# Expert-input rounds of four in cycles of three, ten blocks of twelve turned by VectorE into PSUM

## The chip, the cores and the metric

The kernel runs on one core of one Trainium2 chip. The metric is the device time of the program in microseconds, the median of three runs. The engines are TensorE (PE, with its weight loads as PEld), VectorE (DVE), ScalarE (ACT), GpSimd (POOL) and SyncE (SP), which issues most of the DMAs.

## The reference

One layer on 256 tokens of width 1024: a token-mixing sublayer (neighbourhood attention and spatial gating, merged by gates), a layer norm, then product-key retrieval of single-neuron experts and a second layer norm. The change is in the expert part, which is this:

```python
def block(xt):
    q = (xt @ wq).reshape(PEER_BLOCK, PEER_HEADS, PEER_KEY_DIM)
    ...
    vals, pos = lax.top_k(cand, PEER_TOPK)
    ...
    ids = e1 * PEER_N_KEYS + e2
    g = jax.nn.softmax(vals, axis=-1)
    a = jnp.einsum('td,thkd->thk', xt, u_tab[ids])
    hid = (jax.nn.gelu(a.astype(jnp.float32)) * g).astype(xt.dtype)
    return jnp.einsum('thk,thkd->td', hid, v_tab[ids])
```

There are 8 heads with 16 experts each, out of 16,384 experts.

## The kernel before

The kernel gathers nothing. It computes `gelu(u_tab @ x)` for all 16,384 experts in 128 blocks of 128 experts, keeps it in the SBUF tile `H`, and multiplies it by a table of weights that is zero but for the chosen experts. The table `expert_weights` lies in DRAM; GpSimd adds the weights into it with 256 indirect DMAs (L510), 128 for each half of the tokens, and counts them in the semaphores `scattered0` and `scattered1`.

An expert block needs its 128 x 1024 rows of `u_tab` with the model dimension on the partitions, in two parts: `uT_hi` (rounded by ScalarE) and `uT_lo` (the rest, subtracted by VectorE). `expert_inputs` (L1406) then makes 8 x 3 matmuls of 256 columns into a PSUM bank, and ScalarE writes the gelu to `H` (L684).

The blocks come in this order on TensorE:

- 44 blocks (`NPRE`) while VectorE picks the experts. All are transposed by TensorE, alternately into PSUM banks 6, 7 and 2, 3, and their matmuls go to banks 0 and 1. The gelu of the last one reads bank 1.
- 84 blocks, the main loop: 21 rounds of four slots (`main_four`), with matmuls into banks 4 and 5. Slot 0 of each round is transposed by TensorE, eight instructions at L1302 into banks 6 and 7, after the matmuls of slot 1 of the round before. Slots 1 to 3 are turned by VectorE with one 32 x 32 stream transpose (L1060) from `u_raw` to the SBUF tile `uT_raw`, which shares its place with `uT_lo`. For such slots SyncE loads the rows in "squares", four DMAs of 128 KB (L353), so that the 32 x 32 transposes add up to a whole one. Slot 0 is one plain DMA of 512 KB.
- 24 "fills" (L1448): small output matmuls of one token half, for which `scattered0` is enough. SyncE loads `g_fill` and `v_raw` for them.
- the outputs of 128 blocks (L1462), which need `scattered1`, the table's rows `g_in`, and `v_hi` and `v_lo`. SyncE waits for `scattered1` between the second and the third of four `v_raw` loads, and issues four `g_in` loads there.
- the last layer norm and the stores.

Each engine works in the order in which its code stands, and loops are loops on the chip. VectorE's order in a round that begins at block n is: turn n+1, subtract n, turn n+2, subtract n+1, turn n+3, subtract n+2, subtract n+3. A turn of block m waits for the load and for `a_done` m-3, which is the end of the matmuls of block m-4, because `uT_raw` lies over `uT_lo`. ScalarE's order is: round block n+2, gelu of block n, round n+3, gelu of n+1, and so on, always two blocks ahead. `a_done` counts blocks whose matmuls are done, `act_done` those whose gelu is done, `u_turned` turned blocks, `u_read` blocks transposed by TensorE, `uT_hi_done` and `uT_lo_done` the two parts.

## Time and profile before

| what | us |
| --- | --- |
| median of three runs | 1054.69 |
| the three runs | 1054.55, 1054.69, 1058.62 |
| the profiled execution | 1058.16 |
| its span in the trace | 1056.3 |
| TensorE busy | 1031.3 |
| VectorE busy | 842.8 |
| ScalarE busy | 456.8 |
| GpSimd busy | 450.2 |
| main loop, 84 blocks | about 417 to 679.04 |
| fills | 679.04 to 723.26 |
| outputs | from 727.97 |

The span runs from the first to the last instruction of one execution. Busy times of the engines overlap. In the rows below, "us, us" are a start from the span's start and a duration; a bracket at the end of a row is how long the engine stood idle before it, and who released it. Matmuls are pipelined, so the starts of successive ones lie closer than their durations.

### The profile page before, as it was taken

The numbers are of one execution on the slowest core, as the hardware profiler recorded it, in microseconds if no ns is written. First come the engines' busy times: TensorE is split into PE (matmuls) and PEld (weight loads), VectorE is DVE, ScalarE is ACT, GpSimd is POOL, SyncE is SP. The second block draws the span as 40 slices with busy tenths as digits, with TensorE's granted clock in tenths as the row PEclk, the third lists the DMA queues.
The fourth block names the chain that finished last, engine by engine and source line by source line (L and its number), as shares of the span: only waits on it lengthen the run. The fifth ranks groups of instructions, "written<-read, shape, count | busy, mean of one in ns | idle before, by whom it ended". The sixth has DMA issues, their size and how long they took to land.

```text
span 1056.3 us, 20475 instructions
## 1 busy us (share of the span) xinstructions
PE 1031.3 (98%) x6739; PEld 926.0 (88%) x6739; DVE 842.8 (80%) x1578; ACT 456.8 (43%) x658; POOL 450.2 (43%) x332
## 2 busy tenths in 40 slices
PE   8999999999999999999999999997999999999996
PEld 7878898899999999999999999834888888888885
DVE  4475457787999999988888888414999999999887
ACT  4374534444443434444444444202445454444442
POOL 3910000038888888888888888872000000000000
PEclk9999999999999999999999999998999999999998
DMA  9875679644766668887778787698888889988772
GB/s 315 249 277 192 230 263 315 218 139 84 144 139 142 138 136 170 192 171 161 175 169 173 167 171 167 145 321 279 271 270 271 264 270 270 269 268 270 240 242 100
DMA packets 155252, 223.06 MB, mean 211 GB/s; under 512 B 48592, under 2 KB 101136, under 8 KB 155216
## 3 DMA queue, kind: packets, MB, share of 16 engines
q1 hardware_dynamic: 117776, 221.17, 66.6%
q0 software_dynamic: 37440, 1.43, 10.3%
q8 instruction: 20, 0.33, 0.1%
q14 instruction: 16, 0.13, 0.0%
HBM read 204.59 MB, written 17.96 MB: 211 GB/s over the span
## 4 chain that ended last, share of the span: by engine, by line
PE 45%; POOL 38%; issue 8%; DVE 4%; DMA 2%; ACT 1%; SPq 0%; POOLq 0%; DVEq 0%; ACTq 0%
POOL expert_weights L510 38%; PE ps L1462 29%; PE ps L1365 14%; DVE w_lo L992 1%; DMA expert_weights<-gw,cell 1%; DMA w_raw<-in_w_in_dram 1%; PE ps L1254 1%; ACT w_hi L633 1%; PE ps L1232 1%; DMA v_raw<-in_peer_v_dram 0%; DVE small L754 0%; PE ps L1242 0%; DVE v_lo L1098 0%; DVE xres L1154 0%; DVE xres L1140 0%
## 5 line engine op out<-in xcount | busy, mean ns | idle before, releaser
L510 POOL DMA_INDIRECT expert_weights<-gw,cell x256 | 412.3, 1611 | 251.3 <-DVE gw L979 168.5
L1406 PE MATMUL ps<-act_hi,uT_hi 128*128 128x256 f32 x1024 | 294.9, 288 | 0.0
L1406 PE MATMUL ps<-act_hi,uT_lo 128*128 128x256 f32 x1024 | 289.9, 283 | 0.0
L1406 PE MATMUL ps<-act_lo,uT_hi 128*128 128x256 f32 x1024 | 289.7, 283 | 0.0
L719 ACT ACTIVATE v_hi<-v_raw 128x512 fp32r<-128x512 f32 x256 | 147.7, 624 | 210.3 <-PE ps L1462 160.9
L1406 PEld LDWEIGHTS ps<-act_lo,uT_hi 128*128 128x128 f32 x1024 | 196.6, 192 | 0.0
L1406 PEld LDWEIGHTS ps<-act_hi,uT_hi 128*128 128x128 f32 x1024 | 196.6, 192 | 0.0
L1406 PEld LDWEIGHTS ps<-act_hi,uT_lo 128*128 128x128 f32 x1024 | 196.3, 192 | 0.0
L1098 DVE TENSOR_TENSOR v_lo<-v_raw,v_hi 128x512 fp32r<-128x512 f32 x256 | 164.9, 686 | 17.8 <-ACT v_hi L719 17.7
L1462 PE MATMUL ps<-v_hi,hid_hi 128*128 128x512 f32 x464 | 144.8, 392 | 6.0 <-DVE hid_lo L1115 6.0
L1060 DVE STREAM_TRANSPOSE uT_raw<-u_raw 128x1024 f32<-128x1024 f32 x63 | 136.5, 2167 | 13.6 <-PE ps L1406 13.5
L1462 PE MATMUL ps<-v_hi,hid_lo 128*128 128x512 f32 x464 | 144.5, 391 | 0.0
L1462 PE MATMUL ps<-v_lo,hid_hi 128*128 128x512 f32 x464 | 144.2, 391 | 0.0
L684 ACT ACTIVATE H<-ps 128x256 f32 (+1 forms) x128 | 49.1, 384 | 206.4 <-PE ps L1406 204.9
L992 DVE TENSOR_TENSOR w_lo<-w_raw,w_hi 128x2048 fp32r<-128x2048 f32 (+1 forms) x34 | 78.7, 2313 | 52.8 <-ACT w_hi L633 52.8
L1462 PEld LDWEIGHTS ps<-v_hi,hid_hi 128*128 128x128 f32 x464 | 87.4, 189 | 25.8 <-DVE hid_lo L1115 7.8
L1462 PEld LDWEIGHTS ps<-v_hi,hid_lo 128*128 128x128 f32 x464 | 87.7, 189 | 18.4
L1462 PEld LDWEIGHTS ps<-v_lo,hid_hi 128*128 128x128 f32 x464 | 87.7, 189 | 18.3
L1365 PE MATMUL ps<-act_hi,w_hi 128*128 128x256 f32 x320 | 92.6, 290 | 3.8 <-DVE act_lo L1035 1.8
L1365 PE MATMUL ps<-act_hi,w_lo 128*128 128x256 f32 x320 | 91.2, 285 | 0.0
L1365 PE MATMUL ps<-act_lo,w_hi 128*128 128x256 f32 x320 | 91.2, 285 | 0.0
L1065 DVE TENSOR_TENSOR uT_lo<-uT_raw,uT_hi 128x1024 fp32r<-128x1024 f32 x63 | 75.8, 1204 | 14.7 <-ACT uT_hi L689 14.7
(171 smaller groups left out, 1436.2 us busy)
## 6 DMA issues: line engine op xcount, KB each, us to landing
v_raw<-in_peer_v_dram SPq DMA_DIRECT2D x152, 512.0 KB, 4.5
u_raw<-in_peer_u_dram SPq DMA_DIRECT2D x65, 512.0 KB
u_raw<-in_peer_u_dram SPq DMA_DIRECT2D x252, 128.0 KB
w_raw<-in_w_in_dram SPq DMA_DIRECT2D x8, 2048.0 KB, 8.9
expert_weights<-zeros SPq DMA_DIRECT2D x16, 1024.0 KB, 11.9
g_in<-expert_weights SPq DMA_DIRECT2D x104, 128.0 KB, 3.6
w_raw<-in_peer_wq_dram SPq DMA_DIRECT2D x4, 2048.0 KB, 10.4
w_raw<-in_w_out_dram SPq DMA_DIRECT2D x2, 2048.0 KB, 9.7
```

What stands on the lines that cost most here:

```text
L510: pool.indirect_dma_start(out=table_cells, out_offset=bass.IndirectOffsetOnAxis(ap=cell[:, t, k:k + 1], axis=0), in_=gw[:, t, k:k + 1], in ...
L633: act.activation(w_hi[:, hc % 2, k0:KW], half_source(hc)[:, k0:KW], ACT.Copy).then_inc(s["w_hi_done"], 1)
L684: act.activation(H[:, bass.ds(b * T, T)], ps[:, bank, 0:T], ACT.Gelu_apprx_tanh) \
L719: act.activation(v_hi[:, k, d * 512:(d + 1) * 512], v_raw[:, k, d * 512:(d + 1) * 512], ACT.Copy).then_inc(s["v_hi_done"], 1)
L992: dve.tensor_tensor(w_lo[:, hc % 2, k0:KW], half_source(hc)[:, k0:KW], w_hi[:, hc % 2, k0:KW].bitcast(F32), ALU.subtract).then_inc(s["w_lo ...
L1060: dve.transpose(uT_raw[:, slot].rearrange("p k (c i) -> p c k i", c=NQ), u_raw[:, slot, :].rearrange("p (c j k) -> p c k j", c=NQ, k=KD)). ...
L1065: dve.tensor_tensor(uT_lo[:, slot].rearrange("p a b -> p (a b)"), uT_raw[:, slot].rearrange("p a b -> p (a b)"), uT_hi[:, slot].rearrange( ...
L1098: dve.tensor_tensor(v_lo[:, slot, d * 512:(d + 1) * 512], v_raw[:, slot, d * 512:(d + 1) * 512], v_hi[:, slot, d * 512:(d + 1) * 512].bitc ...
L1232: ins = pe.matmul(ps[:, 4, b * T:(b + 1) * T], qT[p0:p0 + DH, h // 2, b * P:(b + 1) * P], kT[p0:p0 + DH, h // 2, :], start=True, stop=True)
L1365: ins = pe.matmul(dst, l, r, start=opens, stop=(hc == hcs[-1] and k == KW - 1 and part == 2), skip_group_check=True)
L1406: ins = pe.matmul(ps[:, bank, 0:T], (uT_hi, uT_hi, uT_lo)[part][:, slot, k, :], (act_hi, act_lo, act_hi)[part][:, k, :], start=(k == 0 and ...
L1462: ins = pe.matmul(ps[:, 2 * t + d, :], h, v[:, k, d * 512:(d + 1) * 512], start=(opens and part == 0), stop=(closes and part == 2), skip_g ...
```

## The change

Three rounds form a cycle, and there are seven cycles. In a cycle VectorE turns slots 1 to 3 of all three rounds and also slot 0 of the third, ten blocks of twelve; TensorE transposes the slot 0 of the first two rounds. `uT_raw` is gone: the turn writes a pair of PSUM banks, 2 and 3 or 0 and 1 in turn for slots 1 to 3, and 6 and 7 for slot 0 (`turned_into`). ScalarE and VectorE then read both parts' source from PSUM, so that `rest_uT` serves for all blocks. A turn no longer waits for `a_done`. It waits until the subtraction that last read the same pair is done (`uT_lo_done`), and for slot 2 of a cycle's first round, whose pair is banks 0 and 1 that the gelus of the first 44 blocks read, also for `act_done` n-2. SyncE loads slot 0 of a cycle's third round in squares. The loops of SyncE, ScalarE, VectorE and TensorE now hold a cycle of twelve blocks in place of a round of four.

```diff
--- before.py
+++ after.py
@@ -37,6 +37,10 @@
 NPRE = 44
 GROUP = 4
 ROUNDS = (NB - NPRE) // GROUP
+CYCLE = 3
+CYCLES = ROUNDS // CYCLE
+TURNS = (3, 3, 4)
+TURNED = (0, 3, 7)
 BODY = 4
 AHEAD = 2
 FILLS = 24
@@ -201,7 +205,6 @@
     u_raw = sb("u_raw", [P, 4, D], 153 * K1)
     uT_hi = sb("uT_hi", [P, 4, KD, P], 169 * K1, F32R)
     uT_lo = sb("uT_lo", [P, 4, KD, P], 185 * K1, F32R)
-    uT_raw = sb("uT_raw", [P, 4, KD, P], 185 * K1)
     cell = sb("cell", [P, TB, SLOTS], 201 * K1, U32)
     gw = sb("gw", [P, TB, SLOTS], 202 * K1)
     zeros = sb("zeros", [P, ZEROS], 205 * K1)
@@ -242,6 +245,10 @@
     def block_of(n):
 
         return NB - NPRE // 2 + n if n < NPRE // 2 else n - NPRE // 2
+
+    def turned_into(r, slot):
+
+        return 6 if slot == 0 else (2, 0)[(r + slot + 1) % 2]
 
     def acc(j):
 
@@ -381,18 +388,29 @@
         sp.wait_ge(s["u_read"], NPRE)
         for k in range(1, GROUP):
             load_u_squares(block_of(NPRE + k), k)
-        with sp.Fori(0, ROUNDS - 1) as i:
-            sp.wait_ge(s["u_read"], i + (NPRE + 1))
-            load_u(GROUP * i + block_of(NPRE + GROUP), 0)
+        def next_round(j, r):
+
+            b = CYCLE * GROUP * j + block_of(NPRE + GROUP * (r + 1))
+            if r < 2:
+                sp.wait_ge(s["u_read"], 2 * j + (NPRE + r + 1))
+            else:
+                sp.wait_ge(s["u_turned"], sum(TURNS) * j + TURNED[2])
+            (load_u_squares if r == 1 else load_u)(b, 0)
             for k in range(1, GROUP):
-                sp.wait_ge(s["u_turned"], (GROUP - 1) * i + k)
-                load_u_squares(GROUP * i + block_of(NPRE + GROUP + k), k)
+                sp.wait_ge(s["u_turned"], sum(TURNS) * j + (TURNED[r] + k))
+                load_u_squares(b + k, k)
+
+        with sp.Fori(0, CYCLES - 1) as j:
+            for r in range(CYCLE):
+                next_round(j, r)
+        for r in range(CYCLE - 1):
+            next_round(CYCLES - 1, r)
 
         sp.wait_ge(s["scattered0"], 16 * SLOTS)
-        sp.wait_ge(s["u_read"], NPRE + ROUNDS)
+        sp.wait_ge(s["u_turned"], sum(TURNS) * (CYCLES - 1) + TURNED[2])
         load_fill(0)
         for k in range(1, GROUP):
-            sp.wait_ge(s["u_turned"], (GROUP - 1) * (ROUNDS - 1) + k)
+            sp.wait_ge(s["u_turned"], sum(TURNS) * (CYCLES - 1) + TURNED[2] + k)
             load_fill(k)
         for f in range(GROUP, FILLS):
             sp.wait_ge(s["fill_done"], f - GROUP + 1)
@@ -684,10 +702,11 @@
             act.activation(H[:, bass.ds(b * T, T)], ps[:, bank, 0:T], ACT.Gelu_apprx_tanh) \
                 .then_inc(s["act_done"], 1)
 
-        def round_turned(turned, slot):
+        def round_turned(turned, banks, slot):
             act.wait_ge(s["u_turned"], turned)
             act.activation(uT_hi[:, slot].rearrange("p a b -> p (a b)"),
-                           uT_raw[:, slot].rearrange("p a b -> p (a b)"), ACT.Copy).then_inc(s["uT_hi_done"], 1)
+                           ps[:, banks:banks + 2, :].rearrange("p a b -> p (a b)"),
+                           ACT.Copy).then_inc(s["uT_hi_done"], 1)
 
         for n in range(NPRE):
             if n + 2 <= NPRE:
@@ -696,21 +715,24 @@
                     if after == n + 2:
                         route_exp(batch)
             else:
-                round_turned(1, 1)
+                round_turned(1, turned_into(0, 1), 1)
             gelu(n, n % 2, block_of(n))
 
-        def main_step(i, k, tail):
-
+        def main_step(j, r, k, tail):
+
+            turned = sum(TURNS) * j + TURNED[r]
             if k < 2:
-                round_turned((GROUP - 1) * i + (k + 2), k + 2)
+                round_turned(turned + (k + 2), turned_into(r, k + 2), k + 2)
             elif not tail:
-                if k == 2:
-                    round_uT(i + (NPRE + 1), 6, uT_hi[:, 0])
+                if k == 3:
+                    round_turned(sum(TURNS) * j + (sum(TURNS) + 1 if r == 2 else TURNED[r + 1] + 1),
+                                 turned_into((r + 1) % CYCLE, 1), 1)
+                elif r == 1:
+                    round_turned(sum(TURNS) * j + TURNED[2], turned_into(r, 0), 0)
                 else:
-                    round_turned((GROUP - 1) * i + GROUP, 1)
-            else:
-                pass
-            gelu(GROUP * i + (NPRE + k), 4 + k % 2, GROUP * i + block_of(NPRE + k))
+                    round_uT(2 * j + (NPRE + (r + 2) // 2), 6, uT_hi[:, 0])
+            n = GROUP * r + NPRE + k
+            gelu(CYCLE * GROUP * j + n, 4 + k % 2, CYCLE * GROUP * j + block_of(n))
 
         def round_v(m, k, landed):
 
@@ -720,11 +742,13 @@
                                ACT.Copy).then_inc(s["v_hi_done"], 1)
 
         act.wait_ge(s["route_done"], len(BATCHES))
-        with act.Fori(0, ROUNDS - 1) as i:
+        with act.Fori(0, CYCLES - 1) as j:
+            for r in range(CYCLE):
+                for k in range(GROUP):
+                    main_step(j, r, k, False)
+        for r in range(CYCLE):
             for k in range(GROUP):
-                main_step(i, k, False)
-        for k in range(GROUP):
-            main_step(ROUNDS - 1, k, True)
+                main_step(CYCLES - 1, r, k, r == CYCLE - 1)
 
         for k in range(BODY):
             round_v(k, k, 16 * (FILLS // GROUP) + 16)
@@ -1052,31 +1076,30 @@
                 spent = pre_split(spent, PICK_COST[n % 3])
             spent = route(batch, spent)
 
-        def turn(n, slot, landed):
-
+        def turn(n, r, slot, landed):
+
+            banks = turned_into(r, slot)
             dve.wait_ge(s[f"u_in{slot}"], landed)
-
-            dve.wait_ge(s["a_done"], n - 3)
-            dve.transpose(uT_raw[:, slot].rearrange("p k (c i) -> p c k i", c=NQ),
+            dve.wait_ge(s["uT_lo_done"], n - (1 if slot == 3 or (r, slot) == (0, 1) else 3 if slot == 0 else 2))
+            if (r, slot) == (0, 2):
+
+                dve.wait_ge(s["act_done"], n - 2)
+            dve.transpose(free(ps[:, banks, :], (Q, NQ), (P, KD), (1, Q)),
                           u_raw[:, slot, :].rearrange("p (c j k) -> p c k j", c=NQ, k=KD)).then_inc(s["u_turned"], 1)
 
-        def rest_turned(n, slot):
-            dve.wait_ge(s["uT_hi_done"], n + 1)
-            dve.tensor_tensor(uT_lo[:, slot].rearrange("p a b -> p (a b)"),
-                              uT_raw[:, slot].rearrange("p a b -> p (a b)"),
-                              uT_hi[:, slot].rearrange("p a b -> p (a b)").bitcast(F32), ALU.subtract) \
-                .then_inc(s["uT_lo_done"], 1)
-
-        with dve.Fori(0, ROUNDS) as i:
-            n = GROUP * i + NPRE
-            for k in range(1, GROUP):
-                before = 8 * NPRE if k == 1 else 0
-                turn(n + k, k, 16 * NQ * i + (before + 16 * NQ))
-                if k == 1:
-                    rest_uT(n, 6, 0)
-                else:
-                    rest_turned(n + (k - 1), k - 1)
-            rest_turned(n + (GROUP - 1), GROUP - 1)
+        with dve.Fori(0, CYCLES) as j:
+            for r in range(CYCLE):
+                n = CYCLE * GROUP * j + (NPRE + GROUP * r)
+                for k in range(1, GROUP):
+                    before = 8 * NPRE if k == 1 else 0
+                    turn(n + k, r, k, 16 * NQ * CYCLE * j + (before + 16 * NQ * (r + 1)))
+                    if k == 1 and r < 2:
+                        rest_uT(n, 6, 0)
+                    else:
+                        rest_uT(n + (k - 1), turned_into(r, k - 1), k - 1)
+                if r == 1:
+                    turn(n + GROUP, 2, 0, (2 + NQ) * 16 * j + (8 * NPRE + (2 + NQ) * 16))
+                rest_uT(n + (GROUP - 1), turned_into(r, GROUP - 1), GROUP - 1)
 
         def fill_hidden(b, place, landed):
 
@@ -1425,19 +1448,22 @@
             pre_four(i, False, False)
         pre_four(NPRE // 4 - 1, False, True)
 
-        def main_four(i, last):
+        def main_four(j, r, last):
 
             for k in range(GROUP):
-                n = GROUP * i + (NPRE + k)
+                n = CYCLE * GROUP * j + (NPRE + GROUP * r + k)
                 pe.wait_ge(s["uT_lo_done"], n + 1)
                 pe.wait_ge(s["act_done"], n - 1)
                 expert_inputs(k, 4 + k % 2)
-                if k == 1 and not last:
-                    transpose_u(16 * i + (8 * NPRE + 32), 0, 6)
-
-        with pe.Fori(0, ROUNDS - 1) as i:
-            main_four(i, False)
-        main_four(ROUNDS - 1, True)
+                if k == 1 and r != 1 and not last:
+                    landed = 2 * 16 if r == 0 else (2 + NQ) * 16 + 16
+                    transpose_u((2 + NQ) * 16 * j + (8 * NPRE + landed), 0, 6)
+
+        with pe.Fori(0, CYCLES - 1) as j:
+            for r in range(CYCLE):
+                main_four(j, r, False)
+        for r in range(CYCLE):
+            main_four(CYCLES - 1, r, r == CYCLE - 1)
 
         def fill(i, opens=False):
```

VectorE at the start of its main loop, before. `STREAM_TRANSPOSE` is the turn, `TENSOR_TENSOR` the subtraction that gives `uT_lo`:

```order
L1060 STREAM_TRANSPOSE uT_raw<-u_raw 128x4x8x32 [waits a_done]
L907 REGISTER_ALU
L908 TENSOR_TENSOR uT_lo<-ps,uT_hi 128x1024 [waits uT_hi_done]
L1057 REGISTER_ALU
L1059 REGISTER_ALU [waits u_in2]
L1060 STREAM_TRANSPOSE uT_raw<-u_raw 128x4x8x32 [waits a_done]
L1064 REGISTER_ALU
L1065 TENSOR_TENSOR uT_lo<-uT_raw,uT_hi 128x1024 [waits uT_hi_done]
```

The same place now, the first round of a cycle, slots 1 to 3:

```order
L1087 STREAM_TRANSPOSE ps<-u_raw 128x4x8x32 [waits uT_lo_done]
L931 REGISTER_ALU
L932 TENSOR_TENSOR uT_lo<-ps,uT_hi 128x1024 [waits uT_hi_done]
L1082 REGISTER_ALU
L1087 STREAM_TRANSPOSE ps<-u_raw 128x4x8x32 [waits act_done,uT_lo_done,u_in2]
L931 REGISTER_ALU
L932 TENSOR_TENSOR uT_lo<-ps,uT_hi 128x1024 [waits uT_hi_done]
L1087 STREAM_TRANSPOSE ps<-u_raw 128x4x8x32 [waits uT_lo_done,u_in3]
```

The turns write PSUM, the second one waits for a gelu as well, and the third for VectorE's own last subtraction.

VectorE at the end of a cycle's second round, now:

```order
L1087 STREAM_TRANSPOSE ps<-u_raw 128x4x8x32 [waits uT_lo_done,u_in3]
L931 REGISTER_ALU
L932 TENSOR_TENSOR uT_lo<-ps,uT_hi 128x1024 [waits uT_hi_done]
L1082 ISA
L1087 STREAM_TRANSPOSE ps<-u_raw 128x4x8x32 [waits uT_lo_done,u_in0]
L931 REGISTER_ALU
L932 TENSOR_TENSOR uT_lo<-ps,uT_hi 128x1024 [waits uT_hi_done]
```

Before, two subtractions stood together there at the end of every round; a fourth turn, of the next round's slot 0, has come between them.

TensorE between slots 1 and 2 of a round, before (the last of slot 1's 24 matmuls, the transposes, the first of slot 2's):

```order
L1406 MATMUL ps<-act_hi,uT_lo 128x256
L1300 ISA
L1302 MATMUL ps<-ident,u_raw 128x128 [waits u_in0]
L1302 MATMUL ps<-ident,u_raw 128x128 x7
L1432 REGISTER_ALU
L1406 MATMUL ps<-act_hi,uT_hi 128x256 [waits act_done,uT_lo_done]
```

The same place of a cycle's second round now:

```order
L1429 MATMUL ps<-act_lo,uT_hi 128x256
L1429 MATMUL ps<-act_hi,uT_lo 128x256
L1455 REGISTER_ALU
L1429 MATMUL ps<-act_hi,uT_hi 128x256 [waits act_done,uT_lo_done]
L1429 MATMUL ps<-act_lo,uT_hi 128x256
```

There the eight transposes are gone; in the first and the third round they still stand.

## Rows read from the trace of the kernel before

**Rows 1.** Page, part 4: the chain that ended last, shares by engine:

```profile
...
PE 45%; POOL 38%; issue 8%; DVE 4%; DMA 2%; ACT 1%; SPq 0%; POOLq 0%; DVEq 0%; ACTq 0%
...
```

**Rows 2.** The same chain around the seam, in time: start us, us, what:

```profile
...
720.13 4.43 DMA expert_weights<-gw,cell
...
726.61 4.40 DMA v_raw<-in_peer_v_dram
...
734.17 8.06 PE ps L1462 x34
```

**Rows 3.** GpSimd's line L510 in the whole span: duration ns min/median/max, first and last start:

```profile
...
L510 POOL DMA_INDIRECT expert_weights<-gw,cell x256: 1543/1545/3591, 226.6 to 720.1; - x128
...
```

**Rows 4.** Timeline of GpSimd in two stretches: start us, us, what, idle before:

```profile
...
504.83 1.55 POOL L510 DMA_INDIRECT expert_weights<-gw,cell  x1 [0.30 <-issue]
...
694.03 1.54 POOL L510 DMA_INDIRECT expert_weights<-gw,cell  x1 [0.30 <-issue]
...
```

**Rows 5.** Timeline of TensorE, fills and first outputs:

```profile
...
679.04 32.53 PE L1448 MATMUL ps<-v_raw,g_fill 128*128 128x512 f32 x72
...
719.59 3.67 PE L1448 MATMUL ps<-v_raw,g_fill 128*128 128x512 f32 x8 [0.47 <-DMA v_raw<-in_peer_v_dram]
727.97 1.22 PE L1462 MATMUL ps<-v_hi,hid_hi 128*128 128x512 f32 x2 [4.71 <-DVE hid_lo L1115]
...
732.40 0.94 PE L1462 MATMUL ps<-v_lo,hid_hi 128*128 128x512 f32 x2
...
```

**Rows 6.** Timeline of VectorE at the first output block:

```profile
...
726.70 0.42 DVE L1108 TENSOR_TENSOR g_in<-H,g_in 128x256 f32<-128x256 f32 x1 [0.50 <-DMA g_in<-expert_weights]
727.16 0.29 DVE L1113 CAST hid_hi<-g_in 128x256 fp32r<-128x256 f32 x1
...
```

**Rows 7.** Busy time by engine, most of the main loop: us, then busy (count) each:

```profile
...
425.00:670.00 245.00, 245.00 (x2054) 245.00 (x2053) 217.50 (x139) 107.98 (x158) 204.78 (x128) 1.00 0.81 172
...
```

**Rows 8.** Timeline of TensorE around one of its eight-transpose groups:

```profile
...
660.74 0.28 PE L1406 MATMUL ps<-act_hi,uT_lo 128*128 128x256 f32 x1
660.86 1.06 PE L1302 MATMUL ps<-ident,u_raw 128*128 128x128 f32 x8
661.68 0.36 PE L1406 MATMUL ps<-act_hi,uT_hi 128*128 128x256 f32 x1
...
```

**Rows 9.** Timeline of VectorE in one round of the main loop:

```profile
...
499.60 2.16 DVE L1060 STREAM_TRANSPOSE uT_raw<-u_raw 128x1024 f32<-128x1024 f32 x1 [0.19 <-PE ps L1406]
501.69 1.18 DVE L908 TENSOR_TENSOR uT_lo<-ps,uT_hi 128x1024 fp32r<-128x1024 f32 x1
...
505.48 1.19 DVE L1065 TENSOR_TENSOR uT_lo<-uT_raw,uT_hi 128x1024 fp32r<-128x1024 f32 x1
506.58 2.16 DVE L1060 STREAM_TRANSPOSE uT_raw<-u_raw 128x1024 f32<-128x1024 f32 x1
...
512.02 2.16 DVE L1060 STREAM_TRANSPOSE uT_raw<-u_raw 128x1024 f32<-128x1024 f32 x1 [0.19 <-PE ps L1406]
...
```

**Rows 10.** Timeline of ScalarE at the same round's end:

```profile
...
512.12 0.38 ACT L684 ACTIVATE H<-ps 128x256 f32 x1 [1.55 <-PE ps L1406]
...
```

**Rows 11.** VectorE's groups, 420 to 680 us: busy us, mean ns, idle before:

```profile
...
L1060 DVE STREAM_TRANSPOSE uT_raw<-u_raw 128x1024 f32<-128x1024 f32 x62 | 134.3, 2167 | 13.5 <-PE ps L1406 13.5
L1065 DVE TENSOR_TENSOR uT_lo<-uT_raw,uT_hi 128x1024 fp32r<-128x1024 f32 x63 | 75.8, 1204 | 14.7 <-ACT uT_hi L689 14.7
L908 DVE TENSOR_TENSOR uT_lo<-ps,uT_hi 128x1024 fp32r<-128x1024 f32 x20 | 23.9, 1196 | 0.0
...
```

**Rows 12.** Timeline of SyncE's queue in the same round:

```profile
...
501.95 8.79 SPq L353 DMA_DIRECT2D u_raw<-in_peer_u_dram  x12
...
```

**Rows 13.** Page, part 6: a 128 KB load, median us to landing:

```profile
...
g_in<-expert_weights SPq DMA_DIRECT2D x104, 128.0 KB, 3.6
...
```

**Rows 14.** TensorE's loop branch in the main loop, duration ns min/median/max:

```profile
...
L1438 PEldq COMPARE_BRANCH  x20: 76/208/221, 429.5 to 665.5; - x20
...
```

**Rows 15.** Waits of weight loads, whole span: total us, times, longest:

```profile
...
PEld ps L1365 <- issue: 7.8, 10, 2.1
...
```

## The prediction

> **What bounds the kernel now.** I read the page's shares of the chain first, then the chain in order of time around the place where the main loop ends, then the timelines there, and last one round of the main loop on each engine.
>
> The chain that ended last gives TensorE 45% and GpSimd 38% of the span [rows 1]. GpSimd's part is the scatter of L510: 256 indirect DMAs, the first at 226.6, the last at 720.1 us [rows 3], one every 1.85 us (1.55 busy and 0.30 of issue). It keeps that pace both while VectorE is busy and after 694, when it does little more than the fills' short products [rows 4], so VectorE's load does not set it. The last scatter lands 4.43 us after its start at 720.13; SyncE, which waits for it, then issues the `g_in` loads, and behind them in its queue the `v_raw` load that lands after 4.40 us; outputs run without a break from 734.17 [rows 2]. So the second half starts at a time that the scatter sets. All that this change touches is the main loop, 84 expert blocks between 417 and 679 us, beside that scatter.
>
> In the loop TensorE itself has no gap: 245.00 of 245.00 us busy [rows 7]. Its loop ends at 679.04 and 24 fills follow, the last 8 matmuls of them to 723.26; then it stands 4.71 us before the first output block, which runs from 727.97 to 733.34, and 0.83 us more before 734.17 [rows 2, 5]. A shorter loop only widens these holes. A longer one eats two reserves: VectorE waited 0.50 us for `g_in` before the first product at 726.70 [rows 6], and TensorE had the 0.83 us. So a loop that ends D us later costs D - 1.33 us at the end, and one that ends earlier gives nothing. What the 84 blocks do counts only through that.
>
> **The change, part by part.**
>
> *Seven transpose groups leave TensorE.* One block is 24 matmuls at 0.12 us, 2.88 us; eight transposes move the next matmul from 660.86 to 661.68, and the second after it by 0.08 more, 0.90 in all [rows 8]. A round is 4 x 2.88 + 0.90 = 12.42, which is 512.02 - 499.60 [rows 9]. Before, 20 groups; after, 13. TensorE's own loop: 7 x 0.90 = 6.3 us shorter.
>
> *Seven transposes go to VectorE*, 70 for 63. One occupies 2.09 us to the next start (499.60 to 501.69), a subtraction 1.10 (505.48 to 506.58) [rows 9]. A cycle of three rounds: 10 x 2.09 + 12 x 1.10 = 34.1 us. TensorE's cycle is 12 x 2.88 + 2 x 0.90 = 36.4. VectorE is no bound by sum, with 2.3 us to spare.
>
> *Waits of VectorE on itself.* The turn of slot 3, and of slot 1 in the first round, waits until the subtraction just ahead of it is done. A VectorE instruction that waits for the one before starts 0.04 after its end (726.70 + 0.42 to 727.16) [rows 6]; without a wait the next starts 0.09 before the end (505.48 + 1.19 to 506.58) [rows 9]. So 0.13 each, four a cycle, 0.5 us, within the 2.3.
>
> *One new wait at the first round's slot 2.* Before, turning block m waited for the matmuls of m-4. After, in that slot, it waits for `act_done` m-2, the gelu of m-3: one whole block later. Behind it in VectorE's order is the subtraction of block m-1, for which TensorE waits. Let 0 be when VectorE sees block m-3 finished. TensorE began m-2 at -0.20, since a block's last matmul ends 0.16 after the next could start (660.74 + 0.28 against 660.86) and 0.04 passes to the waiter [rows 6, 8]. The gelu starts at 0.10 (512.12 against 512.02) and lasts 0.38 [rows 9, 10]; the turn starts at 0.52, the subtraction at 2.61, and it ends at 3.80 (1.19); TensorE starts m-1 at 3.84. It was free at -0.20 + 2.88 = 2.68. So it stands **1.16 us** in every cycle, in a place where nothing covers it, 7 x 1.16 = 8.1 us.
>
> *VectorE afterwards.* From the turn at 0.52 on it must deliver the subtraction of the second block of the last round in time: 8 turns, 9 subtractions, three self-waits, 0.52 + 16.7 + 9.9 + 0.5 = 27.6. TensorE needs it at 3.84 + 8 x 2.88 + 0.90 = 27.8. Margin 0.2 us, so just no second stall.
>
> *The price of a turn into PSUM.* No row shows VectorE writing PSUM. Nearest rows: the same subtraction reads PSUM in 1196 ns and SBUF in 1204, so the memory there costs nothing; the turn, 2167 ns, is held by more than element count, being twice the length of one that reads as many elements [rows 11]. From below: as fast as that subtraction, 1.0 us less, which brings the loop nearer its 6.3 us gain and the end nothing. From above no row limits it; as an estimate of the far end I double the fixed part of an instruction. A product of 256 elements takes 0.42 us [rows 6] and a subtraction of 1024 takes 1.204, so 1.02 ns an element and 0.16 us fixed: x = 0.16. I choose no change, by the rows nearest to it. With x us more per turn, the stall grows by x and a second one appears of 8x - 0.2: the loop gets 7 x (9x - 0.2) longer, once that is above zero. The Trainium skill (Perfetto Trace Analysis, Optimizing Scalar/DVE Operations) puts VectorE's access overhead at about 60 ns on SBUF and 125 on PSUM. By it x = 0.065 and the loop would be another 2.7 us longer, the end 1058; the subtraction's rows show no such difference.
>
> *Copies and subtractions out of PSUM* replace those out of SBUF: by the same rows nothing. *Loads*: slot 0 of the last round is now turned, so 16 squares instead of 12 are issued in one round. At 8.79 / 12 = 0.73 us each [rows 12] they take 11.7 us, and the slot's four have about 6 us from their last issue to the turn that needs them, against 3.6 us to land [rows 13]. Nothing. If the cover went, each microsecond late would be one of the loop.
>
> **Sum.** Loop: -6.3 + 8.1 = +1.8 us. End: 1.8 - 1.33 = +0.5 us. The profiled execution took 1058.16 us (span 1056.3), so 1058.7; the three runs' median is 1054.69, 3.5 below it, and they spread from 1054.55 to 1058.62. Forecast **1055.2**.
>
> **The rivals.**
>
> *The turn into PSUM is dearer (slower).* Place: all 70 turns. Price 7 x (9x - 0.2) more. It decides, for 0.5%, from x = 0.10; at 0.16 it is +8.7, 1064. For: the chain of VectorE has 0.2 us of margin, and no row shows the write. Against: the subtraction's two rows.
>
> *TensorE's loop body is three times as long (slower).* It now holds 12 blocks, 314 matmuls with their weight loads. In the trace the branch back takes at most 221 ns and TensorE shows nothing [rows 7, 14]. If a body of that length is not held and has to be read again at each of 6 iterations, the nearest row is the longest issue gap of its straight code, 2.1 us [rows 15]: +12.6, and 1067. For: only the length. The Trainium skill (Runtime: NRT & Kernel Launch, Instruction fetch mechanics) says that a taken branch outside the fetched window stalls, and gives TensorE's memory as 2048 instructions, which this body fits; by that, nothing. The trace shows short bodies only.
>
> *The loop does get shorter, the end does not move (same).* If the new wait does not bite, for instance since VectorE's turn starts earlier than I reckon, the loop ends up to 6.3 us earlier, TensorE stands 11 us instead of 4.71 ahead of the outputs, and the time is 1054.7. That would be the change not doing what it says: the time freed is given back at the scatter.
>
> *The end moves forward after all (faster).* With fills ended earlier the last scatter meets fewer loads. Its 4.43 us could fall to the 3.6 of a small load, and `v_raw`'s 4.40 likewise [rows 2, 13]: 1.6 us, 1053. To pass 0.5% the scatter's pace would have to change too, which rows 4 speak against.
>
> **How the numbers follow.** 0.5% is 5.3 us, about what a measurement of this kernel can tell from no change. Forecast 0.53 (its own range 1053 to 1057); dearer turn 0.25, of which half stays under the 0.5%; loop body or late loads 0.08; shorter loop with the same end 0.06; faster 0.08, of which 0.05 beyond 0.5%. So slower 0.12 + 0.08, about 0.21 with rounding to full hundreds, faster 0.05, same 0.74. The range 1051.5 to 1062 leaves out the far end of the faster case, the dear half of the turn above x = 0.14, and the loop body.
>
> **What would show it.** Right: a gap on TensorE of about 1.2 us once in 12 blocks, ahead of the second block of the cycle's first round, released by VectorE's subtraction; the turn waiting for ScalarE's gelu just before; the last fill matmul near 725; scatter first and last as before; outputs unbroken from 734 to 735. Wrong: turns of other length than 2.17 us, a gap at the loop's branch, or the last scatter starting at another time than 493.5 us after the first. The forecast falls if outputs start unbroken before 732 or after 739.

## The result

| | median us | runs |
| --- | --- | --- |
| before | 1056.54 (1054.39 to 1059.66) | 20 |
| changed | 1058.66 (1056.89 to 1060.52) | 20 |

The ratio is 1.0018, with a 95% interval of 1.0010 to 1.0027: the change costs 1.9 us (1.1 to 2.9). The range on record holds the time, and it is within the 0.5% that was called no change. But several steps of the forecast's working failed, and their errors partly cancel. With the one new wait taken away (below), the same kernel is 7 us faster than the kernel before.

The profiled execution of the changed kernel took 1058.98 us, its span 1057.2. The page's shares of the chain that ended last, and the scatter's line (its duration min/median/max in ns, first and last start):

```profile
PE 89%; DVE 4%; DMA 3%; issue 2%; ACT 1%; SPq 0%; DVEq 0%; ACTq 0%
```

```profile
L528 POOL DMA_INDIRECT expert_weights<-gw,cell x256: 1543/1545/3596, 225.1 to 707.5; - x128
```

Where rows 1 had GpSimd with 38% of the chain, it is gone from it. Rows 3 had the last of 256 scatters 493.5 us after the first; now it is 482.4 us. The scatter lost 11 us, though nothing in the change touches it. What ends last now is TensorE all the way through the loop and, through the fills, TensorE with the `v_raw` loads that it waits for. Its timeline at the end of the loop, in the fills and at the first outputs, where rows 5 stood:

```profile
680.92 8.75 PE L1474 MATMUL ps<-v_raw,g_fill 128*128 128x512 f32 x20
...
723.30 3.92 PE L1474 MATMUL ps<-v_raw,g_fill 128*128 128x512 f32 x8 [0.34 <-DMA v_raw<-in_peer_v_dram]
730.95 1.22 PE L1488 MATMUL ps<-v_hi,hid_hi 128*128 128x512 f32 x2 [3.73 <-DVE hid_lo L1138]
...
733.67 0.75 PE L1488 MATMUL ps<-v_hi,hid_hi 128*128 128x512 f32 x2
```

The fills start 455.8 us after the first scatter, where it was 452.5 before: the loop is 3.3 us longer, not 1.8. (The two traces differ in how long the part ahead of the scatter took, so stretches are counted from the first scatter here.) The outputs start at 730.95 and run unbroken from there; the second gap of before, 0.83 us, is gone, since nothing waits for the scatter any more. The fills take longer as well, 46.3 us (680.92 to 727.22) for 44.2 before, and 1.9 of these 2.1 us are waits for loads (total, times and longest wait; first before, then now):

```profile
PE ps L1448 <- DMA v_raw<-in_peer_v_dram: 0.9, 2, 0.5
```

```profile
PE ps L1474 <- DMA v_raw<-in_peer_v_dram: 2.8, 7, 0.6
```

The first output matmuls ran at a granted clock of about one half, the lower of the two levels (1.2 GHz for 2.4), after the gap ahead of them. The first of these rows is of the kernel before, the second of the changed one; the last three numbers of a row are the granted clock, the DMA share and GB/s:

```profile
727.97:733.34 5.37, 5.37 (x12) 3.80 (x12) 1.63 (x3) 2.18 (x4) 0.00 (x0) 0.52 0.97 355
```

```profile
730.95:733.67 2.72, 2.72 (x6) 2.15 (x7) 2.63 (x6) 1.66 (x3) 0.00 (x0) 0.50 0.88 302
```

Before, 12 matmuls were slow; now 6. Two slow ones start 0.85 us after the two ahead of them (728.99 to 729.84), two at full clock 0.46 (735.22 to 735.68), so a slow matmul costs 0.2 us and the six fewer give back 1.2.

One cycle of the main loop. First TensorE, the block that opens after the gap in two successive cycles, then ScalarE's gelu of the block that the turn waits for, then VectorE's turn and the subtraction behind it:

```profile
459.48 0.38 PE L1429 MATMUL ps<-act_hi,uT_hi 128*128 128x256 f32 x1 [1.13 <-DVE uT_lo L932]
...
497.22 0.38 PE L1429 MATMUL ps<-act_hi,uT_hi 128*128 128x256 f32 x1 [1.13 <-DVE uT_lo L932]
```

```profile
493.35 0.38 ACT L702 ACTIVATE H<-ps 128x256 f32 x1 [1.58 <-PE ps L1429]
```

```profile
493.87 2.11 DVE L1087 STREAM_TRANSPOSE ps<-u_raw 128x1024 f32<-128x1024 f32 x1 [3.11 <-ACT H L702]
495.89 1.20 DVE L932 TENSOR_TENSOR uT_lo<-ps,uT_hi 128x1024 fp32r<-128x1024 f32 x1
```

This is the wait of the forecast, in its place and in its order: gelu, turn, subtraction, and TensorE idle until that ends. The waits and the groups of the stretch, total, times and longest for the first, busy us, mean ns and idle for the others:

```profile
PE ps L1429 <- DVE uT_lo L932: 7.8, 7, 1.1
```

```profile
L1087 DVE STREAM_TRANSPOSE ps<-u_raw 128x1024 f32<-128x1024 f32 x69 | 146.2, 2118 | 22.2 <-ACT H L702 19.7
L932 DVE TENSOR_TENSOR uT_lo<-ps,uT_hi 128x1024 fp32r<-128x1024 f32 x83 | 99.8, 1205 | 0.0
```

Seven gaps, and turns of 2118 ns where rows 11 had 2167: a turn into PSUM is not longer. That it is 49 ns shorter is not the memory alone: with nothing but the operands' memory changed (below, the PSUM part alone) its mean is 2157. TensorE's loop branch, which rows 14 gave up to 221 ns with the short body:

```profile
L1462 PEldq COMPARE_BRANCH  x6: 76/208/237, 453.3 to 642.0; - x6
```

The long body costs nothing there.

### The profile page after: what moved, and what is told of

It reads as the page before. It is cut to its first block, busy times and chain, and to the rows that moved or that the text cites. A ratio compares the mean times of both kernels' runs of the same rounds, so it can differ in the third digit from the quotient of the medians.

```text
span 1057.2 us, 20229 instructions
## 1 busy us (share of the span) xinstructions
PE 1025.7 (97%) x6683; PEld 919.5 (87%) x6683; DVE 854.0 (81%) x1585; ACT 456.6 (43%) x658; POOL 439.8 (42%) x332
## 4 chain that ended last, share of the span: by engine, by line
PE 89%; DVE 4%; DMA 3%; issue 2%; ACT 1%; SPq 0%; DVEq 0%; ACTq 0%
PE ps L1429 33%; PE ps L1488 29%; PE ps L1388 17%; PE ps L1325 5%; DMA v_raw<-in_peer_v_dram 3%; PE ps L1474 2%; DVE uT_lo L932 1%; PE ps L1277 1%; DVE w_lo L1016 1%; PE ps L1318 1%; PE ps L1255 1%; DMA xres<-in_x_dram 0%; DVE small L778 0%; PE ps L1265 0%; PE ps L1221 0%
## 5 line engine op out<-in xcount | busy, mean ns | idle before, releaser
L528 POOL DMA_INDIRECT expert_weights<-gw,cell x256 | 402.0, 1570 | 249.0 <-DVE gw L1003 167.0
L1087 DVE STREAM_TRANSPOSE ps<-u_raw 128x1024 f32<-128x1024 f32 x70 | 148.3, 2118 | 22.2 <-ACT H L702 19.7
L932 DVE TENSOR_TENSOR uT_lo<-ps,uT_hi 128x1024 fp32r<-128x1024 f32 x128 | 154.1, 1207 | 5.1 <-ACT uT_hi L626 5.1
L707 ACT ACTIVATE uT_hi<-ps 128x1024 fp32r<-128x1024 f32 x70 | 71.7, 1025 | 45.4 <-DVE ps L1087 45.0
```

The lines of the kernel that those rows point to most:

```text
L528: pool.indirect_dma_start(out=table_cells, out_offset=bass.IndirectOffsetOnAxis(ap=cell[:, t, k:k + 1], axis=0), in_=gw[:, t, k:k + 1], in ...
L707: act.activation(uT_hi[:, slot].rearrange("p a b -> p (a b)"), ps[:, banks:banks + 2, :].rearrange("p a b -> p (a b)"), ACT.Copy).then_inc ...
L932: dve.tensor_tensor(uT_lo[:, slot].rearrange("p a b -> p (a b)"), ps[:, banks:banks + 2, :].rearrange("p a b -> p (a b)"), uT_hi[:, slot]. ...
L1087: dve.transpose(free(ps[:, banks, :], (Q, NQ), (P, KD), (1, Q)), u_raw[:, slot, :].rearrange("p (c j k) -> p c k j", c=NQ, k=KD)).then_inc ...
```

## What holds the scatter up

Before an experiment, the trace of before itself, looked at again. GpSimd's scatters take 1.55 us each, but in the main loop of before, 23 of them take 1.67 to 2.60. Two of these, and VectorE beside them:

```profile
521.48 2.20 POOL L510 DMA_INDIRECT expert_weights<-gw,cell  x1 [0.30 <-issue]
523.99 1.68 POOL L510 DMA_INDIRECT expert_weights<-gw,cell  x1 [0.30 <-issue]
```

```profile
521.05 1.21 DVE L1065 TENSOR_TENSOR uT_lo<-uT_raw,uT_hi 128x1024 fp32r<-128x1024 f32 x1
523.02 1.23 DVE L1065 TENSOR_TENSOR uT_lo<-uT_raw,uT_hi 128x1024 fp32r<-128x1024 f32 x1 [0.76 <-ACT uT_hi L689]
```

The scatter that starts at 521.48 finds a subtraction running that ends at 522.26, 0.78 us later, and takes 0.65 longer than usual. The one at 523.99 finds the next, with 0.26 us to run, and takes 0.13 longer. All 23 have such a subtraction (L1065, which reads `uT_raw` and `uT_hi`, both in SBUF) running at their start, and each is longer by what that had left, less some 0.13; together 10.2 of the 11 us. A scatter that is already running when one starts is not held: there were 50 such, none over 1.56 us. And none of the 81 scatters that start while a turn runs (one SBUF input, written to SBUF) takes over 1.56 us, which speaks against the turn before any experiment. From about 470 us on, the round of 12.42 us and the scatters' pace meet in this way twice in 24.84 us, and the scatter of rows 4 at 504.83 lay between.

The three longest of the whole stream, among them the maximum in rows 3, start at 226 to 239 us, long before the loop, while VectorE runs a subtraction of twice the length with two SBUF inputs:

```profile
238.53 3.59 POOL L510 DMA_INDIRECT expert_weights<-gw,cell  x1 [0.30 <-issue]
```

```profile
238.41 2.29 DVE L992 TENSOR_TENSOR w_lo<-w_raw,w_hi 128x2048 fp32r<-128x2048 f32 x1 [1.38 <-ACT w_hi L633]
```

That subtraction (L992) had 2.17 us to run, and the scatter takes 2.04 longer. So the 3.6 us in rows 3 is this delay too, and not a slow start of the queue.

**Theory** (theory B in the texts on record). A scatter cannot start its work while a VectorE instruction with two SBUF inputs runs. The change makes every subtraction read one input from PSUM and so frees the scatter; its end moves from behind the end of the fills to before it; from then on the loop's length decides, and the new wait's cost is paid in full. **Rival.** The scatter is freed by something else of the change (the turn's write to PSUM, the new phase of the engines), or it is still what the end waits for, as the forecast had it, so that a shorter loop gives nothing.

### The wait alone

```diff
             if (r, slot) == (0, 2):
-                dve.wait_ge(s["act_done"], n - 2)
+                dve.wait_ge(s["act_done"], NPRE)
```

The wait guards banks 0 and 1 against the gelus of the first 44 blocks, and that is needed in the first cycle only.

> The changed kernel with one edit: slot 2 of a cycle's first round waits for act_done to reach the constant 44 (the last gelu that reads banks 0 and 1) and no longer for the gelu of the block three before. Both theories expect TensorE's gap of 1.13 us ahead of the second block to stay in the first cycle alone and to go from the six others, so the loop ends some 6.8 us earlier, near 674, at the same start. Theory A (the forecast's): the scatter sets the start of the outputs, so the end does not move by more than 1 us against the changed kernel. Theory B: in the changed kernel the scatter is over by 711 us and no longer the last to arrive, so the end follows the loop: 6 to 7 us less than the changed kernel, some 4 to 5 us less than the kernel before.

Measured: 1050.67 us against 1057.83 of before beside it, ratio 0.9935 (0.9913 to 0.9956): 6.9 us faster than before, where the changed kernel is 1.9 slower. TensorE's gaps and the start of the fills:

```profile
PE ps L1429 <- DVE uT_lo L932: 1.0, 1, 1.0
```

```profile
670.82 8.75 PE L1474 MATMUL ps<-v_raw,g_fill 128*128 128x512 f32 x20
```

```profile
L528 POOL DMA_INDIRECT expert_weights<-gw,cell x256: 1543/1545/3592, 223.4 to 708.7; - x128
```

One gap is left, of the first cycle. The fills start 447.4 us after the first scatter, 8.4 earlier than in the changed kernel, and the time is 8.8 less than the changed kernel's by the two ratios. It is more than the 6 to 7 expected, since a gap costs more than its 1.13 us of shown idleness (below). So theory B: in the changed kernel the loop, and no longer the scatter, sets the end. The forecast's sentence that a shorter loop gives nothing can hold for the kernel before alone, where the scatter comes last; no run shortened that loop and left the scatter held.

### Which operand frees the scatter

Two kernels, each with one half of what the turned blocks' operands became. The first is the changed kernel with a second SBUF input for the subtraction:

```diff
...
+            dve.tensor_tensor(uT_lo[:, slot].rearrange("p a b -> p (a b)"),
+                              act_hi[:, 0:4, :].rearrange("p a b -> p (a b)").bitcast(F32),
+                              uT_hi[:, slot].rearrange("p a b -> p (a b)").bitcast(F32), ALU.subtract) \
...
```

> The changed kernel, but the main loop's subtractions of turned blocks read a second SBUF tile (part of act_hi, so the numbers are not the expert inputs) in place of PSUM; turns still write PSUM. If a subtraction with two SBUF inputs is what holds the scatter up: long scatters (1.65 us and more) come back in the main loop and the last scatter starts 8 us or more later than 707.5. If it was the turn's write to SBUF, or the phase: the last scatter stays near 707.5.

The second is the kernel before with a PSUM input for it, the turns still writing SBUF:

```diff
-                              uT_raw[:, slot].rearrange("p a b -> p (a b)"),
+                              ps[:, 2:4, :].rearrange("p a b -> p (a b)"),
```

> The kernel before, but the subtractions of turned blocks read PSUM banks 2 and 3 (which hold other data, so the numbers are not the expert inputs) in place of uT_raw; turns still write SBUF. If a subtraction with two SBUF inputs is what holds the scatter up: the long scatters in the main loop are gone and the last scatter starts 8 us or more before 720. If it is the turn's write to SBUF, or the phase: the last scatter stays near 720.

The scatter's line of the first, then of the second:

```profile
L528 POOL DMA_INDIRECT expert_weights<-gw,cell x256: 1543/1545/3595, 223.1 to 734.8; - x128
```

```profile
L510 POOL DMA_INDIRECT expert_weights<-gw,cell x256: 1543/1545/3589, 224.7 to 705.6; - x128
```

Two SBUF inputs: 511.7 us from the first to the last, 29 more than in the changed kernel, and the one run took 1071.94 us. One PSUM input: 480.9 us, 13 less than in the kernel before, with the turns still writing SBUF and the round unchanged (the one run took 1055.71 us). Of the 13 us, 10.4 are the scatters' own busy time (401.9 us for 412.3) and 2.1 a single wait of GpSimd for its earlier DMAs, 1.8 us for 3.9. That wait was 1.8 to 5.6 us in the kernels here, which is why their streams differ by some microseconds without a held scatter. One scatter of the first kernel, and the pair of subtractions that it starts in:

```profile
498.61 2.44 POOL L528 DMA_INDIRECT expert_weights<-gw,cell  x1 [0.30 <-issue]
```

```profile
497.22 2.41 DVE L1092 TENSOR_TENSOR uT_lo<-act_hi,uT_hi 128x1024 fp32r<-128x1024 f32 x2
```

The subtractions end at 499.63, 1.02 us after the scatter's start, and it takes 0.90 longer. The turn's write and the phase are excluded as causes. The Trainium skill (SBUF — State Buffer, Who interferes with whom) states the rule: a VectorE instruction with two SBUF inputs contends with a GpSimd instruction that reads SBUF, since its second input comes through the read interface that the two share. These runs agree. The scatter reads its cells and weights from SBUF, and is held for the rest of the VectorE instruction, less some 0.13 us: by at most 1.06 us in the loop of before. That the interface is the reason is the skill's statement; the runs show which operands and which order hold the scatter.

### The PSUM part alone

The kernel before, rounds of four, with turns into PSUM pairs:

```diff
...
-            dve.wait_ge(s["a_done"], n - 3)
-            dve.transpose(uT_raw[:, slot].rearrange("p k (c i) -> p c k i", c=NQ),
+            dve.wait_ge(s["uT_lo_done"], n - (2 if slot == 2 else 1))
+            if slot == 2:
+                dve.wait_ge(s["act_done"], NPRE)
+            dve.transpose(free(ps[:, turned_into(slot), :], (Q, NQ), (P, KD), (1, Q)),
...
```

> The kernel before with one part of the change alone: the turns write PSUM (slots 1 and 3 banks 2 and 3, slot 2 banks 0 and 1) and the subtractions read it; rounds of four and nine blocks of twelve turned, as before. Theory B (the memory of the operands is what frees the scatter): the 2.2 and 1.7 us scatters that stood once in 24.84 us are gone, the last scatter starts 8 to 12 us earlier than 720.1, the loop ends where it did (679 plus or minus 1), and the time falls by 1 to 3 us against the kernel before. The rival (the cycle's new phase of the engines, not the memory, frees it): scatters as before, last start near 720, time as before within 1 us.

```profile
L513 POOL DMA_INDIRECT expert_weights<-gw,cell x256: 1543/1545/3594, 224.4 to 704.7; - x128
```

```profile
678.13 21.93 PE L1450 MATMUL ps<-v_raw,g_fill 128*128 128x512 f32 x48
```

The scatter is 480.3 us, 13 shorter, a little more than expected, and none of its scatters in the loop is lengthened. The time is 1056.16 us, ratio 0.9989 (0.9974 to 1.0003), 1.2 us less but not clear of zero. With the scatter out of the way the loop decides, which here is 453.7 us, 1.2 more than before (a first gap of 1.0 us came with the wait for the last early gelu). Against it the cycle of twelve with the same constant wait has 447.4 and 1050.67: the seven transpose groups taken from TensorE are worth about 5.5 us (the difference of the two times) once the scatter does not hide them.

### The reserve, from both sides

The kernel before without the last 16 scatters, and the changed kernel without them:

```diff
-         (0, 7, 0, 16), (1, 6, 0, 16), (1, 7, 0, 16)]
+         (0, 7, 0, 16), (1, 6, 0, 16)]
...
-                sp.wait_ge(s["scattered1"], 16 * SLOTS)
+                sp.wait_ge(s["scattered1"], 16 * (SLOTS - TOPK))
```

> The kernel before with the last 16 of the 256 scatters left out (head 7 of the second token half, so those experts' weights are missing), and the wait for them lowered accordingly. The scatter then ends some 30 us earlier. Theory B, in which the scatter set the start of the outputs before the change, but with loop and fills only 1.3 to 4 us behind it: the time falls by 1.5 to 4 us and no more, and the outputs start when the fills' end allows, near 727, without the second gap. Rival (the scatter had not been the last to arrive in the kernel before): no change within 1 us.

> The changed kernel with the same 16 scatters left out. Theory B: its scatter was already over before the fills ended, so the time stays within 1 us of the changed kernel. Rival (the scatter still sets its end): it falls by 2 us or more.

Before: 1055.31 against 1058.14, ratio 0.9977 (0.9962 to 0.9992), 2.4 us less. Changed: ratio to before 1.0009 (0.9995 to 1.0022), where the uncut one has 1.0018 (1.0010 to 1.0027): no clear difference. The scatter had been the last to arrive before, by 2.4 us (0.8 to 4.0), and is not after.

The other side is a loop made longer, the kernel before with every group of eight transposes made twice:

```diff
                 if k == 1 and not last:
+                    pe.wait_ge(s["u_in0"], 16 * i + (8 * NPRE + 32))
+                    for c in range(KD):
+                        pe.transpose(ps[:, 6 + c // 4, (c % 4) * P:(c % 4 + 1) * P],
+                                     columns(u_raw[:, 0, :], c), ident[:])
                     transpose_u(16 * i + (8 * NPRE + 32), 0, 6)
```

> The kernel before with each of the main loop's 20 groups of eight TensorE transposes made twice (the first eight are repeated into the same banks). The loop gets 20 x 0.90 = 18 us longer, or a little less, the added eight costing at least 20 x 0.48 = 9.6 if transposes cost only their issue of 0.06 us. Both theories expect the end to follow it but for a reserve of 1.3 to 4 us: 14 to 17 us slower. If instead the time rises by the whole of what the loop grows, there was no reserve; if by less than 10 us with a loop 18 us longer, something else gives.

```profile
695.08 8.75 PE L1452 MATMUL ps<-v_raw,g_fill 128*128 128x512 f32 x20
```

```profile
L510 POOL DMA_INDIRECT expert_weights<-gw,cell x256: 1543/1545/3595, 224.9 to 718.4; - x128
```

The fills start 470.2 us after the first scatter, 17.7 more than before: 0.89 us a group, as rows 8 gave. The time is 1073.41 against 1058.14, 15.3 more. So 2.4 us of the 17.7 are swallowed. It is the same number as by the cut, but with an interval of 12.7 to 18.9 us for the time it could be anything from nothing to 5 us; this run shows that the end follows a longer loop, and does not size the reserve.

### Fewer fills

The changed kernel with the constant wait and `FILLS = 20` in place of 24.

> The changed kernel with the constant wait, and 20 fills in place of 24. A fill costs TensorE 1.81 us (4 matmuls at 0.452) and saves 1.36 us of outputs (6 at 0.227). If loop and fills alone set the outputs' start: 4 x 0.45 = 1.8 us less than with 24 fills. If the scatter, whose last weights land near 713, takes over once 7.2 us of fills are gone: the outputs start near 717, and the time is 0 to 1.5 us more than with 24 fills.

```profile
719.49 1.22 PE L1488 MATMUL ps<-v_hi,hid_hi 128*128 128x512 f32 x2 [8.89 <-DVE hid_lo L1138]
```

1051.19 us, ratio 0.9934 (0.9912 to 0.9956), against 0.9935 with 24 fills: the same. TensorE stands 8.89 us ahead of the outputs, where it stood 3.45 with 24; here the scatter is the last to arrive again (of its chain from 640 to 770 us, GpSimd has 41%), and takes back what the fills gave, as the second half of the expectation had it. The profiled execution is the slowest of the six, 3.0 us over their median, with the longest of the waits for earlier DMAs (5.6 us), so how far behind the scatter is in the others is not known. Loop, fills and scatter end together within a few microseconds at either number.

### The stretches side by side

| kernel | scatter, first to last start | first scatter to first fill | fills | first scatter to outputs | outputs to end | time against before |
| --- | --- | --- | --- | --- | --- | --- |
| before | 493.5 | 452.5 | 44.2 | 501.4 | 328.3 | |
| changed | 482.4 | 455.8 | 46.3 | 505.9 | 326.2 | +1.9 |
| constant wait | 485.3 | 447.4 | 46.4 | 497.3 | 326.4 | -6.9 |
| PSUM part alone | 480.3 | 453.7 | 45.0 | 502.9 | 326.2 | -1.2 |
| before, 16 scatters less | (240 of them) | 452.7 | 45.0 | 502.0 | 326.3 | -2.4 |
| before, transposes twice | 493.5 | 470.2 | 45.2 | 519.3 | 327.7 | +15.3 |

Each row is one profiled execution, up to 1.9 us off the median of its kernel, and the last column compares medians. The two stretches that add up from the first scatter to the end give +2.4 for the changed kernel, -6.0 for the constant wait, -0.6 for the PSUM part, -1.4 with fewer scatters and +17.3 with the transposes twice: each within the interval of its measured time.

For the changed kernel the 2.4 us are: the loop 3.3 longer, the fills 2.1 longer, TensorE's wait ahead of the outputs 1.0 shorter (3.73 for 4.71), and 2.1 less behind the outputs' start. The last is the gap of 0.8 us that is gone and the 1.2 us of the lower clock. Why the fills wait longer for their `v_raw` loads was not settled.

## The forecast, point by point

- **What sets the scatter's pace.** "So VectorE's load does not set it" was wrong, and it is the step that failed first. I compared two scatters of the usual 1.55 us, one in the loop and one after it, and did not list the long ones. The maximum in rows 3 and the mean of 1611 ns on the page against the median of 1545 said that there were some: 256 x 0.066 is 17 us of excess, of which the early ones account for some 6. The rule on two SBUF inputs, cited above, would have pointed there, and I did not weigh it. The change removed the long ones of the loop, and the scatter stopped being the bound.
- **The reserve** was put at 1.33 us, 0.50 for VectorE's wait and 0.83 for TensorE's second gap; leaving out scatters gave 2.4 (0.8 to 4.0), from which 1.33 is not clearly different. In the traces before and changed, 3.0 us come back: 1.0 ahead of the outputs, 0.8 of the second gap, and 1.2 of the lower clock, a term that the forecast left out. It took the speed of the first output block as fixed.
- **The fills** had no term in the sum: the forecast moved them with the loop's end, the last matmul to near 725. They became 2.1 us longer.
- **Seven groups of transposes leave TensorE, 6.3 us**: right. 17.7 us for 20 groups (the transposes made twice) is 0.89 each.
- **The new wait, 1.16 us, seven times**: mechanism, place and number of gaps right, size short. The loop became 6.3 - 7 x = -3.3, so x = 1.37, and the cycle measures 37.74 us (459.48 to 497.22) against 36.36 of work. The term mis-sized is the 0.04 us that I gave each wake-up: the turn started 0.14 after the gelu's end (493.73 to 493.87) and TensorE 0.13 after the subtraction's (497.09 to 497.22), 0.19 more, while the subtraction came 2.02 us after the turn for 2.09. The matmul behind the first one after a gap starts 0.22 us after it in place of 0.12 (497.22 to 497.44), 0.10 that had no term. Together that is the 0.2 us by which 1.16 was short.
- **The price of a turn into PSUM**: taken as nothing, which is about right: -49 ns in the changed kernel, -10 ns with the memory changed alone. The figure of +65 ns that Perfetto Trace Analysis of the Trainium skill led to did not come.
- **VectorE's margin of 0.2 us before a second gap**: no second gap came. Three self-waits of 0.13 are 0.4 and not the 0.5 of the working, and the shorter turns work the same way; the margin itself was not measured.
- **Self-waits, loads, loop body**: as forecast, no gap of TensorE from any of them. The loop body holds 304 matmuls (288 and 16 transposes), not 314.
- **Two prices of the rivals** were added up wrong, without consequence: the held loop body comes to 1067.8 and not 1067, and a turn dearer by 0.14 us to 1062.6, so the range to 1062 ends at 0.13.
- **"A longer loop costs D - 1.33, an earlier end gives nothing"**: the first half right in form, the second wrong after the change, as the constant wait shows by 6.9 us.
- **The sum** came out at +0.5 and the measurement at +1.9. That it is near is partly luck: by the traces the loop was put 1.5 us too short and the fills 2.1, against 1.7 too little for what the seam gives back. The freed scatter, the step that failed first, does not show in this sum, since a loop 3.3 us longer is past the reserve of 2.4 either way; it decides what a shorter loop is worth. (The 1055.2 is also 1.9 us low because the three runs' median was 1054.69 where twenty gave 1056.54.)

## To carry to other kernels

When a slow stream on GpSimd is on the critical path, list the durations of its instructions, not their median, and look at what VectorE does at the start of each long one: instructions with two SBUF inputs delay it, and reading one of the two from PSUM ends that. A guard that only the first iteration needs should wait for a constant; written with the loop's counter it cost 1.37 us a cycle here. And when a change frees the resource that set the end, what was hidden behind it (here the loop's length) is from then on paid in full.

## What was not expected of the hardware

- An indirect DMA of GpSimd that starts while VectorE runs an instruction with two SBUF inputs is longer by what that has left, less some 0.13 us: up to 1.06 us beside a subtraction of 1024 elements and 2.04 beside one of 2048. One that is already running is not held (50 cases, at most 1.56 us), and the subtraction that starts beside it is not either (at most 1.23 us). With a PSUM input in place of one of the two, 46 scatters of the changed kernel's loop started during a subtraction, and took 1.54 to 1.56 us.
- A 128 x 1024 stream transpose from SBUF takes 2167 ns into SBUF, and 2118 (the changed kernel) to 2157 (the PSUM part alone) into PSUM.
- TensorE's loop body of 304 matmuls with their weight loads branches back in at most 237 ns.
